# The fifth and sixth columns of the feed-forward up-projection in PSUM banks 5 and 6, and the norm's sum over partitions inside the fifth

## The chip, the cores and the metric

The kernel runs on one core of a Trainium2 chip. The metric is the device time of one execution in microseconds (us); the number reported is the median of several runs.

## The reference, cut to what matters

Two layers, each with a feed-forward sublayer, a mixer (windowed attention beside a gated recurrence) and another feed-forward sublayer. `x` has 512 rows of 1024 features; the hidden width `D_FF` is 2816. All data are float32.

```python
def rms_norm(x, gain):
    y = xf * lax.rsqrt(jnp.mean(xf * xf, axis=-1, keepdims=True) + NORM_EPS)
    return (y * gain).astype(x.dtype)

def swiglu(h, w_up, w_down):
    gate, up = jnp.split(h @ w_up, 2, axis=-1)
    return (jax.nn.silu(gate) * up) @ w_down

for layer in range(DEPTH):
    h = rms_norm(x, g[0])
    x = x + 0.5 * rms_norm(swiglu(h, w_ffn_in[layer, 0], w_ffn_out[layer, 0]), g[1])
    ...
    h = rms_norm(x, g[4])
    x = x + 0.5 * rms_norm(swiglu(h, w_ffn_in[layer, 1], w_ffn_out[layer, 1]), g[5])
```

## The kernel before, in words

Activations lie transposed: features on the 128 partitions (8 tiles, index k), the 512 rows along the free dimension. Every large product is made of three TensorE passes over split operands: high weight by high activation, high weight by low activation, low weight by high activation. WHI and WLO are the two parts of a weight, HHI and HLO those of the normed input, UHI and ULO those of the hidden activations.

**Weights.** They come as one stream of chunks of 128 x 1024 values, in the order of use. Each chunk goes through a ring of four slots: SP loads it into RAW, ScalarE makes WHI (`split_hi`, line 466), GpSimd subtracts WLO = RAW - WHI (`split_lo`, line 390), TensorE uses it and frees the slot. On ScalarE and GpSimd these splits stand in program order among the other work of the engine, by hand: a split comes no earlier than what stands ahead of it. `w_split` counts chunks that GpSimd has finished, `w_used` those that TensorE has used, and SP loads the next chunk into a RAW slot when `w_split` says that it is free.

**A feed-forward sublayer.** The up-projection has 44 columns of 128 output features, gate and up in turn; two columns make one tile of the hidden activations. The first four columns are done together by `four` (line 795), with k outermost, while the input is still being made: a high pass as HHI arrives (lines 781, 782) and a low pass as HLO arrives (line 789), into banks 0 to 3. Their weights are chunks c0 to c0+3, and column 5 is chunk c0+4, column 6 chunk c0+5, column 7 chunk c0+6. From column 5 on, a loop takes four columns an iteration, one chunk each of 24 matmuls (`chunk`, line 746; lines 760 to 762), into banks 0 to 3 in turn. Before each column TensorE waits with `bank_free` (line 766) for VectorE to have taken the bank's earlier contents.

**The norm.** The gain is multiplied into HHI and HLO; the factor 1/rms of a row, R, is multiplied in later, when VectorE takes a bank (`take`, line 1083; line 1091). ScalarE squares the tiles of X, GpSimd adds them into SS, TensorE sums SS over the partitions with a matrix of ones into bank 4 ("the total", line 810, placed by `pre_total` after the low pass of k = 4), and ScalarE makes R of it with Ln and Exp (`rsqrt_mean`, lines 483 and 485, at the end of `pre`, line 497). In ScalarE's program this is followed by the load of the table for Silu (line 610) and then by the body of the first two tile columns:

```python
act.wait_ge(pre_sum, g + 1)
rsqrt_mean(R[:], bank[4][:], D_MODEL).then_inc(pre_r, 1)
...
act.preload_act_table_set("silu_and_others")
...
elif b == 0:
    split_hi(L, c0 + 5)
```

The splits of c0+6 and c0+7 come after this first body (line 616, 617 with i = 1). VectorE's body takes gate (TMP) and up (UB), multiplies UB by the Silu of TMP (line 1208), and subtracts for ULO (line 1212); ScalarE applies Silu (line 622) and writes UHI (line 627).

Banks 4 to 7 are used for temporaries when X is updated ahead of a sublayer (`TEMPS`, line 100; lines 1155 and 1159), for the totals, and for the last column of the down projection. `x_ready` counts the finished parts of X.

The kernel has four feed-forward sublayers (`ffn`, lines 605, 884 and 1192). The first differs: its X is loaded, and TensorE reaches the total before GpSimd has finished SS.

Of the kernel before, what the change touches and what calls it, by code (L numbers as in the profile page):

```python
# [38 lines left out]
FT = D_FF // P  # L39
# [14 lines left out]
for _m in HALVES:  # L54
# [5 lines left out]
RAW_SLOTS, SPLIT_SLOTS, PROJ_BANKS, SQ_SLOTS = 4, 4, 4, 2  # L60
# [25 lines left out]
LAYER_JOBS = J_DOWN1 + KT  # L86
# [3 lines left out]
HALF = SEQ // 2  # L90
HALVES_OF = [slice(0, HALF), slice(HALF, SEQ)]
SPLIT_TILES = 4
TOTAL_AFTER = 4

INPUT_PARTS = [(k, w) for w in HALVES_OF for k in range(SPLIT_TILES)] + \
    [(k, slice(0, SEQ)) for k in range(SPLIT_TILES, KT)]
FIRST_PARTS = [(k, slice(0, SEQ)) for k in range(KT)]
XT = len(INPUT_PARTS)
# [69 lines left out]
def build_program(nc, xT, stream, params, sinks, rel_bias, one_hot, masks, out):  # L168
    with ExitStack() as ctx:
# [7 lines left out]
        HHI = sb("HHI", [P, KT, SEQ], F32R)  # L177
        HLO = sb("HLO", [P, KT, SEQ], F32R)
# [47 lines left out]
        bank = [ctx.enter_context(nc.psum_tensor(f"bank{n}", [P, SEQ], F32)) for n in range(4)]  # L226
# [13 lines left out]
        proj_free = sem("proj_free")  # L240
# [18 lines left out]
        x_ready = sem("x_ready")  # L259
# [205 lines left out]
        def _(act):  # L465
# [77 lines left out]
            def down(L, s, c0, j0, per, k_outer=False):  # L543
# [50 lines left out]
                if g < LAST:  # L594
                    high(g + 1, 0)
                    split_hi(L, c0 + KT * per + 1)
                    for p in range(1, SPLIT_TILES):
                        high(g + 1, p)
# [6 lines left out]
            def ffn(L, s):  # L605
                c0, j0, c1, j1 = ((C_UP0, J_UP0, C_DOWN0, J_DOWN0), None, (C_UP1, J_UP1, C_DOWN1, J_DOWN1))[s]
                f = s // 2
                act.preload_act_table_set("natural_log_exp_and_others")
                pre(L, s, c0)
                act.preload_act_table_set("silu_and_others")  # L610

                def body(i, first):
                    for b in range(2):
                        n = (L * 2 + f) * FT + i * 2 + (b + 1)
                        if not first:
                            split_hi(L, c0 + 2 * b + 2, i, 4)
                            split_hi(L, c0 + 2 * b + 3, i, 4)
                        elif b == 0:
                            split_hi(L, c0 + 5)

                        act.wait_ge(proj_free, L * LAYER_JOBS + i * 4 + (j0 + 2 * b + 1 + PROJ_BANKS))
                        act.activation(TMP[:], TMP[:], ACT.Silu).then_inc(silu_ready, 1)  # L622
                        act.wait_ge(u_ready, n)
                        if first and b == 0:
                            act.wait_ge(setup_dma, 80)
                        u = UHI[:, b, :] if first else UHI[:, bass.ds(i * 2 + b, 1), :].rearrange("p a n -> p (a n)")
                        act.activation(u, UB[:], ACT.Copy).then_inc(u_hi, 1)  # L627
                body(0, True)
                with act.Fori(1, FT // 2) as i:
                    body(i, False)  # L630
                act.preload_act_table_set("natural_log_exp_and_others")
                down(L, s, c1, j1, DOWN_CHUNKS)
# [112 lines left out]
        def _(pe):  # L745
            def chunk(L, c, tiles, hi, lo, b, i=0, per=0, h_sem=None, h_value=None,
                      ready=True, done=True, signal=w_used, w=None, rhs_w=None):

                slot = c % SPLIT_SLOTS
                assert per % SPLIT_SLOTS == 0  # L750

                if ready:
                    pe.wait_ge(w_split, L * LAYER_CHUNKS + i * per + (c + 1 + RAW_SLOTS))
                dst = bank[b][:] if w is None else bank[b][:, w]
                for at, k, first, last in tiles:
                    if h_sem is not None:
                        pe.wait_ge(h_sem, h_value + (k + 1))
                    lhs = slice(at * P, at * P + P)
                    rhs_hi, rhs_lo = (a[:, k, :] if rhs_w is None else a[:, k, rhs_w] for a in (hi, lo))
                    pe.matmul(dst, WHI[:, slot, lhs], rhs_hi, start=first, stop=False)  # L760
                    pe.matmul(dst, WHI[:, slot, lhs], rhs_lo, start=False, stop=False)  # L761
                    ins = pe.matmul(dst, WLO[:, slot, lhs], rhs_hi, start=False, stop=last)  # L762
                if done:
                    ins.then_inc(signal, 1)
# [5 lines left out]
            FULL = [(k, k, k == 0, k == KT - 1) for k in range(KT)]  # L770
# [24 lines left out]
            def four(L, g, c0, order, after_low):  # L795

                for p, (k, w) in enumerate(parts_of(g)):
                    pe.wait_ge(h_hi, hi_part(g, p))
                    four_high(L, c0, k, HHI, order, w, p == 0, p // 2 + 1 if g == 0 and p in (0, 2) else 0)
                    if g == 0 and p == 3:  # L800
                        pe.wait_ge(rel_dma, 16 * 2)
                        pe.matmul(bank[6][0:HEADS, 0:RELS], rel_sb, oh_sb, start=True, stop=True).then_inc(setup_pe, 1)
                for k in range(KT):
                    pe.wait_ge(h_lo, g * KT + (k + 1))
                    four_low(c0, k, order)
                    after_low(k)
# [5 lines left out]
            def pre_total(L, s):  # L812

                def at(k):
                    if k == TOTAL_AFTER:
                        total(SS[:], 4, (sq_free, L * LAYER_SQ + (Q_PRE[s] + KT + SQ_SLOTS)), pre_sum)
                return at
# [66 lines left out]
            def ffn(L, s):  # L884
                c0, j0, c1, j1 = ((C_UP0, J_UP0, C_DOWN0, J_DOWN0), None, (C_UP1, J_UP1, C_DOWN1, J_DOWN1))[s]
                bank_free(L, j0 + 2)
                g = L * 3 + s
                four(L, g, c0, (0, 1, 2, 3), pre_total(L, s))
                with pe.Fori(1, FT // 2) as i:
                    for n in range(4):  # L890
                        bank_free(L, j0 + n, i, 4)
                        chunk(L, c0 + n, FULL, HHI, HLO, n, i, 4)
                down(L, s, c1, j1, FT, UHI, ULO, (u_lo, (L * 2 + s // 2) * FT))
# [188 lines left out]
        def _(dve):  # L1082
            def take(L, c, dst, src, i=0, per=0, scale=True, four=None):


                if four is not None and four[1] < 3:
                    dve.wait_ge(four_full, L * 12 + four[0] * 3 + (four[1] + 1))
                else:
                    dve.wait_ge(w_used, L * LAYER_CHUNKS + i * per + (c + 1 + SPLIT_SLOTS))
                if scale:  # L1090
                    return dve.tensor_tensor(dst, src, R[:], ALU.mult)  # L1091
                return dve.tensor_copy(dst, src)  # L1092
# [16 lines left out]
            def temp(p):  # L1109

                if p >= 2 * SPLIT_TILES:
                    return bank[TEMPS[p]][:]
# [34 lines left out]
            def pre(L, s):  # L1147
# [3 lines left out]
                for batch in BATCHES if g > 0 else []:  # L1151
                    if batch[0] in (0, SPLIT_TILES):
                        dve.wait_ge(post_r, 2 * (g - 1) + batch[0] // SPLIT_TILES + 1)
# [38 lines left out]
            def ffn(L, s):  # L1192
                c0, j0, c1, j1 = ((C_UP0, J_UP0, C_DOWN0, J_DOWN0), None, (C_UP1, J_UP1, C_DOWN1, J_DOWN1))[s]
                pre(L, s)

                def body(i, first):
                    for b in range(2):
                        n = (L * 2 + s // 2) * FT + i * 2 + (b + 1)
                        if not (first and b == 0):
                            dve.drain()  # L1200

                        for g, dst in enumerate((TMP, UB)):
                            j = 2 * b + g
                            take(L, c0 + (3 if first else j), dst[:], bank[j][:], i, 4,
                                 four=(3 * (s // 2), j) if first else None).then_inc(proj_free, 1)
                        dve.drain()
                        dve.wait_ge(silu_ready, n)
                        dve.tensor_tensor(UB[:], UB[:], TMP[:], ALU.mult).then_inc(u_ready, 1)  # L1208
                        dve.wait_ge(u_hi, n)
                        hi, lo = ((a[:, b, :] if first else a[:, bass.ds(i * 2 + b, 1), :].rearrange("p a n -> p (a n)"))  # L1210
                                  for a in (UHI, ULO))
                        dve.tensor_tensor(lo, UB[:], hi, ALU.subtract).then_inc(u_lo, 1)  # L1212
                body(0, True)
                with dve.Fori(1, FT // 2) as i:
                    body(i, False)
                down(L, s, c1, j1, DOWN_CHUNKS)

            def mixer(L):
# [172 lines left out]
            first, second = HALVES_OF  # L1391
# [112 lines left out]
```

## Time and profile before

| | |
|---|---|
| median of 3 runs | 1951.98 us (1951.89 to 1952.05) |
| span of the profiled execution, from first to last instruction | 1950.2 us |
| TensorE busy (matmul) | 1921.5 us, 99% of the span |
| VectorE, ScalarE, GpSimd busy | 694.2, 694.0 and 870.7 us |
| mean granted TensorE clock | 0.997 |

The profile gives no time of its own execution beside its span; the span is 1.8 us under the median of the runs. A matmul's record of 128 x 512 lasts about 390 ns, while matmuls start 0.227 us apart: they overlap in the pipeline, so a group's end is its last start and that record's length. "Idle before" names the wait that an engine had ahead of a row.

### The profile page before, as it was taken

To read this page: it belongs to the slowest core of one execution; us is meant where nothing else is said; L and a number is where in the kernel's file an instruction comes from. 1 tells how busy PE (TensorE), PEld (TensorE's weight loads), DVE (VectorE), ACT (ScalarE), POOL (GpSimd) and SP (SyncE) were. 2 spreads that over 40 slices of the span, in tenths; PEclk is the share of its full clock that TensorE was granted. 3 is DMA by queue.
4 is the path that set the end of the run, shared out by engine and by line. 5 is a ranking of instruction groups with operands and counts; after the bars stand their busy time and mean duration, and the time that the engine had idled before them with its cause. 6 is when DMAs were issued, how large, how long until landed. Compare 5 with 4: busy or idle time off the path is not lost.

```text
span 1950.2 us, 29511 instructions
## 1 busy us (share of the span) xinstructions
PE 1921.5 (99%) x11306; PEld 1580.6 (81%) x11306; DVE 694.2 (36%) x1103; ACT 694.0 (36%) x1035; POOL 870.7 (45%) x409
## 2 busy tenths in 40 slices
PE   8999999999999999999999999999999999999997
PEld 6888888877778888888888888888777788888887
DVE  5222210376666322210162222105666672222103
ACT  5323232454545323232353232224554453222221
POOL 6444454453235443444454444455422354434452
PEclk9999999999999999999999999999999999999999
DMA  5332323231212222233222323232321123222231
GB/s 180 106 107 86 107 97 110 95 99 55 67 65 74 101 97 96 97 107 109 88 97 87 107 86 105 100 99 86 108 66 56 61 81 108 97 97 97 98 110 63
DMA packets 54329, 182.82 MB, mean 94 GB/s; under 512 B 6728, under 2 KB 10344, under 8 KB 54248
## 3 DMA queue, kind: packets, MB, share of 16 engines
q1 hardware_dynamic: 54248, 181.65, 27.6%
q8 instruction: 62, 1.02, 0.2%
q14 instruction: 19, 0.16, 0.0%
HBM read 179.14 MB, written 2.49 MB: 93 GB/s over the span
## 4 chain that ended last, share of the span: by engine, by line
PE 92%; DVE 5%; DVEq 1%; ACT 1%; POOLq 0%; issue 0%; DMA 0%; SPq 0%; POOL 0%; ACTq 0%
PE bank L760 26%; PE bank L762 26%; PE bank L761 26%; PE pair L931 2%; DVE HLO L1169 2%; PE bank L789 2%; PE bank L781 2%; PE bank L782 2%; PE pair L760 1%; PE pair L762 1%; PE pair L761 1%; DVE SM L1327 1%; PE pair L810 1%; DVE X L1159 1%; DVE pair L1107 0%
## 5 line engine op out<-in xcount | busy, mean ns | idle before, releaser
L395 POOL TENSOR_TENSOR WLO<-RAW,WHI 128x1024 fp32r<-128x1024 f32 (+1 forms) x334 | 790.4, 2386 | 1016.7 <-ACT WHI L474 847.5
L761 PE MATMUL bank<-HLO,WHI 128*128 128x512 f32 (+1 forms) x1632 | 632.2, 387 | 0.0
L760 PE MATMUL bank<-HHI,WHI 128*128 128x512 f32 x1568 | 620.5, 396 | 1.2 <-DVE TMP L1091 1.0
L762 PE MATMUL bank<-HHI,WLO 128*128 128x512 f32 x1568 | 610.7, 390 | 0.0
L474 ACT ACTIVATE WHI<-RAW 128x1024 fp32r<-128x1024 f32 (+1 forms) x334 | 335.5, 1038 | 82.2 <-PE bank L762 61.6
L761 PEld LDWEIGHTS bank<-HLO,WHI 128*128 128x128 f32 x1632 | 306.6, 188 | 60.4 <-issue 0.5
L760 PEld LDWEIGHTS bank<-HHI,WHI 128*128 128x128 f32 x1568 | 294.2, 188 | 67.2 <-issue 3.2
L762 PEld LDWEIGHTS bank<-HHI,WLO 128*128 128x128 f32 x1568 | 294.3, 188 | 61.9
L760 PE MATMUL bank<-UHI,WHI 128*128 128x512 f32 x616 | 242.7, 394 | 0.0
L762 PE MATMUL bank<-UHI,WLO 128*128 128x512 f32 x616 | 241.5, 392 | 0.0
L761 PE MATMUL bank<-ULO,WHI 128*128 128x512 f32 x616 | 239.0, 388 | 0.0
L627 ACT ACTIVATE UHI<-UB 128x512 f32 (+1 forms) x88 | 55.6, 632 | 467.8 <-DVE UB L1208 467.8
L1091 DVE TENSOR_TENSOR UB<-bank,R 128x512 f32<-128x512 f32 x88 | 60.8, 691 | 372.3 <-PE bank L762 372.3
L1092 DVE COPY Y<-bank 128x512 f32<-128x512 f32 x40 | 27.6, 690 | 386.1 <-PE bank L762 363.6
L762 PEld LDWEIGHTS bank<-UHI,WLO 128*128 128x128 f32 x616 | 115.6, 188 | 27.1
L761 PEld LDWEIGHTS bank<-ULO,WHI 128*128 128x128 f32 x616 | 115.6, 188 | 25.9
L760 PEld LDWEIGHTS bank<-UHI,WHI 128*128 128x128 f32 x616 | 115.8, 188 | 23.0
L559 ACT ACTIVATE SQ<-Y 128x512 f32<-128x512 f32 x40 | 25.3, 632 | 281.2 <-DVE Y L1092 281.2
L1091 DVE TENSOR_TENSOR TMP<-bank,R 128x512 f32<-128x512 f32 x88 | 60.9, 692 | 179.0 <-PE bank L762 168.9
L622 ACT ACTIVATE TMP<-TMP 128x512 f32<-128x512 f32 x88 | 55.6, 631 | 151.9 <-DVE TMP L1091 151.8
L1212 DVE TENSOR_TENSOR ULO<-UB,UHI 128x512 f32 (+1 forms) x88 | 60.9, 692 | 80.2 <-ACT UHI L627 80.2
L781 PE MATMUL bank<-HHI,WHI 128*128 128x256 f32 (+1 forms) x272 | 84.2, 334 | 3.5 <-ACT HHI L494 3.4
(203 smaller groups left out, 1832.5 us busy)
## 6 DMA issues: line engine op xcount, KB each, us to landing
RAW<-stream SPq DMA_DIRECT2D x335, 512.0 KB, 3.7
yT<-X SPq DMA_DIRECT2D x16, 128.0 KB, 1.8
X<-xT SPq DMA_DIRECT2D x3, 512.0 KB, 8.7
RAW<-stream SPq DMA_DIRECT2D x2, 256.0 KB, 3.3
X<-xT SPq DMA_DIRECT2D x2, 256.0 KB, 4.5
bias<-rel_scratch SPq DMA_DIRECT2D x4, 128.0 KB
rel_scratch<-SM SPq DMA_DIRECT2D x1, 382.0 KB
mask_sb<-masks SPq DMA_DIRECT2D x1, 256.0 KB, 8.8
```

What stands on the lines that cost most here:

```text
L395: pool.tensor_tensor(WLO[:, n, 0:cols], RAW[:, n, 0:cols], WHI[:, n, 0:cols], ALU.subtract)\
L474: act.activation(WHI[:, n, 0:cols], RAW[:, n, 0:cols], ACT.Copy).then_inc(w_hi, 1)
L622: act.activation(TMP[:], TMP[:], ACT.Silu).then_inc(silu_ready, 1)
L627: act.activation(u, UB[:], ACT.Copy).then_inc(u_hi, 1)
L760: pe.matmul(dst, WHI[:, slot, lhs], rhs_hi, start=first, stop=False)
L761: pe.matmul(dst, WHI[:, slot, lhs], rhs_lo, start=False, stop=False)
L762: ins = pe.matmul(dst, WLO[:, slot, lhs], rhs_hi, start=False, stop=last)
L781: pe.matmul(bank[j][:, w], WHI[:, slot, lhs], hi[:, k, w], start=start, stop=False)
L782: pe.matmul(bank[j][:, w], WLO[:, slot, lhs], hi[:, k, w], start=False, stop=False)
L789: ins = pe.matmul(bank[j][:], WHI[:, slot, lhs], HLO[:, k, :], start=False, stop=k == KT - 1)
L1091: return dve.tensor_tensor(dst, src, R[:], ALU.mult)
L1212: dve.tensor_tensor(lo, UB[:], hi, ALU.subtract).then_inc(u_lo, 1)
```

## The change

The first four columns are done in the order 2, 3, 0, 1, on TensorE, VectorE and ScalarE alike. Columns 5 to 8, one iteration of the loop until now, are written out ahead of it and go to banks 5, 6, 2 and 3. The first two wait for the end of the X updates (`x_ready`) in place of a take; the other two for the first and the second take. The total moves from the low pass of k = 4 into column 5, between its fourth and its fifth weight tile. The down projection's wait for the first ULO becomes a wait for the first two.

```diff
+FIRST_ORDER = (2, 3, 0, 1)
+SECOND_BANKS = (5, 6, 2, 3)
...
                 def body(i, first):
-                    for b in range(2):
-                        n = (L * 2 + f) * FT + i * 2 + (b + 1)
+                    for at in range(2):
+                        b = FIRST_ORDER[2 * at] // 2 if first else at
+                        n = (L * 2 + f) * FT + i * 2 + (at + 1)
                         if not first:
                             split_hi(L, c0 + 2 * b + 2, i, 4)
                             split_hi(L, c0 + 2 * b + 3, i, 4)
-                        elif b == 0:
+                        elif at == 0:
                             split_hi(L, c0 + 5)
...
-                        pe.wait_ge(h_sem, h_value + (k + 1))
+                        pe.wait_ge(h_sem, h_value + (max(k, 1) + 1))
...
-                four(L, g, c0, (0, 1, 2, 3), pre_total(L, s))
-                with pe.Fori(1, FT // 2) as i:
+                four(L, g, c0, FIRST_ORDER, lambda k: None)
+                for n in range(4):
+                    if n < 2:
+                        pe.wait_ge(x_ready, g * XT)
+                    else:
+                        bank_free(L, j0 + n, 1, 4, back=6)
+                    if n == 0:
+                        chunk(L, c0, FULL[:4], HHI, HLO, SECOND_BANKS[0], 1, 4, done=False)
+                        pre_total(L, s)(TOTAL_AFTER)
+                        chunk(L, c0, FULL[4:], HHI, HLO, SECOND_BANKS[0], 1, 4, ready=False)
+                    else:
+                        chunk(L, c0 + n, FULL, HHI, HLO, SECOND_BANKS[n], 1, 4)
+                with pe.Fori(2, FT // 2) as i:
                     for n in range(4):
                         bank_free(L, j0 + n, i, 4)
                         chunk(L, c0 + n, FULL, HHI, HLO, n, i, 4)
...
-                        for g, dst in enumerate((TMP, UB)):
-                            j = 2 * b + g
-                            take(L, c0 + (3 if first else j), dst[:], bank[j][:], i, 4,
+                            j = 2 * at + g
+                            take(L, c0 + (3 if first else j), dst[:], bank[banks[j]][:], i, 4,
                                  four=(3 * (s // 2), j) if first else None).then_inc(proj_free, 1)
...
-                body(0, True)
-                with dve.Fori(1, FT // 2) as i:
-                    body(i, False)
+                body(0, FIRST_ORDER, True)
+                body(1, SECOND_BANKS)
+                with dve.Fori(2, FT // 2) as i:
+                    body(i)
```

## Rows read from the trace of the kernel before

**Rows 1.** Chain of waits of the whole span, shares by engine

```profile
PE 92%; DVE 5%; DVEq 1%; ACT 1%; POOLq 0%; issue 0%; DMA 0%; SPq 0%; POOL 0%; ACTq 0%
```

**Rows 2.** Waits of TensorE: who for whom, us in total, times, longest

```profile
PE bank L789 <- DVE HLO L1169: 3.3, 3, 1.1
```

**Rows 3.** Timeline, second sublayer, TensorE: start us, us, what, [idle before <-releaser]

```profile
629.15 1.02 PE L810 MATMUL pair<-SS,ones 128*128 128x512 f32 x2
629.61 1.49 PE L789 MATMUL bank<-HLO,WHI 128*128 128x512 f32 x4
632.21 2.11 PE L789 MATMUL bank<-HLO,WHI 128*128 128x512 f32 x8 [1.10 <-DVE HLO L1169]
634.56 0.49 PE L760 MATMUL bank<-HHI,WHI 128*128 128x512 f32 x1 [0.24 <-DVE TMP L1091]
...
640.14 0.39 PE L760 MATMUL bank<-HHI,WHI 128*128 128x512 f32 x1
...
645.58 0.39 PE L760 MATMUL bank<-HHI,WHI 128*128 128x512 f32 x1
```

**Rows 4.** Timeline, second sublayer, ScalarE

```profile
630.21 0.69 ACT L483 ACTIVATE R<-pair,eps 128x512 f32<-128x512 f32 x1 [2.46 <-PE pair L810]
...
631.62 1.28 ACT L610 ACT_TABLE_LOAD   x1
632.91 1.06 ACT L474 ACTIVATE WHI<-RAW 128x1024 fp32r<-128x1024 f32 x1
634.46 0.64 ACT L622 ACTIVATE TMP<-TMP 128x512 f32<-128x512 f32 x1 [0.49 <-DVE TMP L1091]
```

**Rows 5.** Timeline, second sublayer, GpSimd

```profile
628.78 2.82 POOL L395 TENSOR_TENSOR WLO<-RAW,WHI 128x1024 fp32r<-128x1024 f32 x1
634.05 2.40 POOL L395 TENSOR_TENSOR WLO<-RAW,WHI 128x1024 fp32r<-128x1024 f32 x1 [2.44 <-ACT WHI L474]
642.25 2.40 POOL L395 TENSOR_TENSOR WLO<-RAW,WHI 128x1024 fp32r<-128x1024 f32 x1 [5.81 <-ACT WHI L474]
```

**Rows 6.** Timeline, second sublayer, VectorE

```profile
629.29 2.86 DVE L1169 SCALAR_TENSOR_TENSOR HLO<-X,par,HHI 128x512 fp32r<-128x512 f32 x1
...
635.13 1.87 DVE L1208 TENSOR_TENSOR UB<-UB,TMP 128x512 f32<-128x512 f32 x1
...
639.87 0.69 DVE L1208 TENSOR_TENSOR UB<-UB,TMP 128x512 f32<-128x512 f32 x1
```

**Rows 7.** DMA issues: out<-in engine op xcount, KB each, us to landing

```profile
RAW<-stream SPq DMA_DIRECT2D x335, 512.0 KB, 3.7
```

**Rows 8.** Timeline, first sublayer, GpSimd and VectorE

```profile
30.77 2.35 POOL L395 TENSOR_TENSOR WLO<-RAW,WHI 128x1024 fp32r<-128x1024 f32 x1
36.47 2.40 POOL L395 TENSOR_TENSOR WLO<-RAW,WHI 128x1024 fp32r<-128x1024 f32 x1 [3.35 <-ACT WHI L474]
37.19 2.23 DVE L1208 TENSOR_TENSOR UB<-UB,TMP 128x512 f32<-128x512 f32 x1
44.68 2.41 POOL L395 TENSOR_TENSOR WLO<-RAW,WHI 128x1024 fp32r<-128x1024 f32 x1 [5.81 <-ACT WHI L474]
```

**Rows 9.** Timeline, first sublayer, TensorE

```profile
28.50 0.39 PE L789 MATMUL bank<-HLO,WHI 128*128 128x512 f32 x1
30.86 1.73 PE L810 MATMUL pair<-SS,ones 128*128 128x512 f32 x2 [1.97 <-POOL SS L419]
36.63 0.49 PE L760 MATMUL bank<-HHI,WHI 128*128 128x512 f32 x1 [0.25 <-DVE TMP L1091]
...
47.62 0.39 PE L760 MATMUL bank<-HHI,WHI 128*128 128x512 f32 x1
```

**Rows 10.** TensorE's clock: windows (us, busy by engine, PEclk, DMA, GB/s), and one wait

```profile
6.84 0.47 PE L781 MATMUL bank<-HHI,WHI 128*128 128x512 f32 x1 [1.49 <-ACT HHI L494]
...
6.00:8.00 2.00, 1.16 (x5) 1.01 (x6) 0.75 (x1) 1.17 (x2) 0.76 (x1) 1.00 0.86 286
...
31.00:35.00 4.00, 4.00 (x9) 2.57 (x10) 0.00 (x0) 2.28 (x3) 2.12 (x1) 0.57 0.51 123
```

More of the change, by code:

```diff
@@ L617, in body @@
                             split_hi(L, c0 + 2 * b + 3, i, 4)
-                        elif b == 0:
+                        elif at == 0:
                             split_hi(L, c0 + 5)
-                        act.wait_ge(proj_free, L * LAYER_JOBS + i * 4 + (j0 + 2 * b + 1 + PROJ_BANKS))
+                        act.wait_ge(proj_free, L * LAYER_JOBS + i * 4 + (j0 + 2 * at + 1 + PROJ_BANKS))
                         act.activation(TMP[:], TMP[:], ACT.Silu).then_inc(silu_ready, 1)
                         act.wait_ge(u_ready, n)
-                        if first and b == 0:
+                        if first and at == 0:
                             act.wait_ge(setup_dma, 80)
@@ L1194, in ffn, with body @@
                 pre(L, s)
[L1196 to L1199, printed above, removed]
+                def body(i, banks=(0, 1, 2, 3), first=False):
+                    for at in range(2):
+                        b = banks[2 * at] // 2 if first else at
+                        n = (L * 2 + s // 2) * FT + i * 2 + (at + 1)
+                        if not (first and at == 0):
                             dve.drain()
                         for g, dst in enumerate((TMP, UB)):
-                            j = 2 * b + g
-                            take(L, c0 + (3 if first else j), dst[:], bank[j][:], i, 4,
+                            j = 2 * at + g
+                            take(L, c0 + (3 if first else j), dst[:], bank[banks[j]][:], i, 4,
                                  four=(3 * (s // 2), j) if first else None).then_inc(proj_free, 1)
```

## The prediction, made before the changed kernel was run

> **What bounds the kernel now.** I began with the chain of waits: nine tenths of the span are TensorE itself [rows 1], so a microsecond in which TensorE has no work is a microsecond of the run, and one saved on another engine is worth nothing unless TensorE stood waiting for it. TensorE's own list of waits is short; its entry for this place is three waits of 1.1 us each for VectorE's HLO [rows 2], one in each feed-forward sublayer but the first. So I read the place where the first four columns end and the fifth begins, engine by engine, in the second sublayer (631 to 655 us). The third and fourth sublayers show the same rows 366.7 and 964.5 us later.
>
> TensorE there [rows 3]: the sum over partitions ("the total") starts at 629.15; four low-part matmuls of k = 5; a wait until 632.21 for HLO of k = 6; eight more; a wait until 634.56 for VectorE to take bank 0; then the columns: fifth at 634.56, sixth at 640.14, seventh at 645.58. From sixth to seventh is 5.44 us, 24 matmuls 0.227 apart. The fifth took 5.58: a column behind a wait costs 0.14 more.
>
> What matters most stands on the other engines. ScalarE waits for the total, ends the Ln at 630.90, makes R, loads the silu table, and only then, at 632.91, splits the weights of column 6 [rows 4]. GpSimd subtracts their low half from 634.05 to 636.45 and that of column 7 from 642.25 to 644.65 [rows 5]. TensorE needs these at 640.14 and 645.58. So the total has 3.69 us to spare for column 6 and only 0.93 us for column 7.
>
> **The change, part by part.**
>
> *Order of the first four columns (2, 3, 0, 1).* The same matmuls on the same data; VectorE and ScalarE follow in the same order. Cost 0. The wait for the second low half of U before the down projection is over some hundred microseconds before.
>
> *Fifth and sixth column in banks 5 and 6.* The fifth needs no take any more, only that X is complete, which the high pass has already waited for. It follows the last low-part matmul, whose record ends at 632.21 + 2.11 = 634.32 and which began 0.39 before [rows 3], at 633.93: so it starts at 634.15 in place of 634.56. GpSimd has its weights ready at 628.78 + 2.82 = 631.60 [rows 5], which hides that wait. Columns 7 and 8 wait in banks 2 and 3 for the first two takes, which come before their weights do.
>
> *The total leaves the low pass.* Its four followers end at 629.61 + 1.49 = 631.10; back to back they take 3 x 0.227 + 0.39 = 1.07, so they began at 630.03, and the total held TensorE for 0.88. Nothing is gained by its going: k = 6 waits for an HLO that VectorE ends at 629.29 + 2.86 = 632.15 [rows 6], and TensorE follows 0.06 later. The wait grows instead: k = 5 can start when its own HLO is done, about 629.4, and its record then ends near 630.5, so the gap is 1.7 in place of 1.10.
>
> *The total comes into the fifth column, after 12 matmuls.* It starts at 634.15 + 12 x 0.227 = 636.87 in place of 629.15: 7.72 later. Everything behind it on ScalarE moves by that: R, the table load, the splits of columns 6 and 7, which stand behind the wait in program order; and on GpSimd and VectorE what waits for those. Column 6 is ready at 636.45 + 7.72 = 644.17, and TensorE, which has the fifth done at 636.87 + 0.88 + 2.72 = 640.47, waits 3.8 us. It runs from 644.23 to 649.8. Column 7 is ready at 644.65 + 7.72 = 652.37 and starts at 652.43 in place of 645.58: 6.85 later, and 0.14 for its own restart. Per sublayer **+6.99**, three times **+20.97**. Behind it the columns run again: column 8 is ready at 642.25 + 2 x 2.40 + 7.72 = 654.8 and wanted at 658. The loads that SP issues behind these splits move too; the one for column 10 goes out at 644.2, takes some 3.7 [rows 7], and is split after 652.
>
> Does the 14.5 us from the total to column 7's weights stay? It holds a VectorE product (TMP x UB) that starts at 635.13 and takes 1.87, where the next one takes 0.69 [rows 6]. It ends 0.55 after GpSimd's subtraction; in the first sublayer it takes 2.23 and ends again 0.55 after GpSimd's [rows 8]. That is the pattern of being held until GpSimd is done. In the changed kernel Silu no longer waits 0.49 for its take [rows 4], but the product meets the same subtraction, so I keep the whole length. The low end: the product is not held and starts 0.49 sooner, 1.18 + 0.49 less in each of four sublayers, 6.7 less in all. The high end is the same chain with a slow clock ahead of it (first rival).
>
> The Trainium skill (SBUF — State Buffer, "SBUF: two separate sides") says that VectorE with two SBUF inputs and GpSimd hold their common ports one at a time, for a whole instruction. By that rule the 0.49 is lost again as I took it; by ports that shared their bandwidth the sum would be some 2 us less in all. The trace agrees with the rule.
>
> *First sublayer.* Now the total waits for GpSimd's last addition until 30.86, and ends, at a slow clock, at 32.59; the fifth column starts at 36.63, the seventh at 47.62 [rows 9]. Then: the low pass runs on without the total from 28.50 + 0.227 by 12 matmuls to 31.45; its weights for column 5 are ready at 30.77 + 2.35 = 33.12 [rows 8], and that is now what the total stands behind. Total: start 33.12 + 0.06 + 0.14 + 2.72 = 36.04, end 37.06 (1.02 at full clock), 4.47 later. Column 7 is ready at 44.68 + 2.41 + 4.47 = 51.56, starts at 51.62 in place of 47.62: **+4.14** with its restart.
>
> Sum: 20.97 + 4.14 = **+25.1 us**. The profile has only its span, 1950.2 us, 1.8 under the median of the runs; I add to the median: 1951.98 + 25.1 = **1977.1 us**.
>
> **Rivals.**
>
> *Slow clock in the lengthened gap.* In the first sublayer TensorE's clock fell from 2.4 GHz to 1.2 GHz after a gap of 1.97 [rows 9]: from 31 to 35 us the mean granted is 0.57, a loss of 4 x 0.43 = 1.72. A gap of 1.49 at the start left it at full speed [rows 10]. The new gaps ahead of the total are 1.7 (three) and 33.18 - 31.61 = 1.6 (first): between the two, a little nearer to 1.49, so I take no fall. If it falls, the total comes up to 1.72 later each time: 1977.1 + 6.9 = 1984.0. The same loss after the wait of 3.8 costs nothing: column 6 would end at 649.8 + 1.7 = 651.5, before column 7's weights.
>
> The Trainium skill (TensorE: Matmul & The Clock Gate, Part 1) says that the clock falls after idleness and that the point where it changes varies from run to run. By that each of the four gaps could fall or not, anywhere from 1977.1 to 1984.0.
>
> *Only column 6 late.* If ScalarE reached column 7's split while column 6 still ran, the loss would be 644.23 - 640.14 = 4.09 three times, 1.2 in the first (36.47 + 2.40 + 4.47 + 0.06 = 43.40 against 42.18), and 0.56 of restarts: 14.1, **1966.1**. It needs 2.6 us off the chain; against it, the products, copies and Silu between the two splits wait for each other in turn.
>
> *Not slower: the weights come in time.* If column 6 were ready by 640.47 and column 7 likewise, the fifth column would start 0.41 sooner and without its 0.14, and the total would cost its 0.88, which a wait covers now: +0.33 three times; the first sublayer would gain 36.63 - 33.18 - 0.88 = 2.57. Together -1.6: **1950.4**. That decides on whether column 6's split stands ahead of R on ScalarE. In the code and in [rows 4] it stands behind R and the table load.
>
> **How the numbers follow.** Forecast 0.68 (with its low end); slow clock 0.16; only column 6 late 0.08; in time 0.05; anything else 0.03. The range holds the first two: from 1977.1 - 6.7, about 1970, to 1984.5. Measurement tells about 0.2%, 3.9 us, from no change. Faster by that has no mechanism here: 0.02; same 0.05; slower 0.93.
>
> **What would show it.** In the changed kernel's trace, three of four sublayers alike: the total about 7.7 later relative to the high pass; TensorE idle some 3.8 before column 6 and some 2.6 (1.0 with a slow clock) before column 7, released by GpSimd's WLO; the wait for TMP gone; HLO's wait near 1.7; product at 1.9. Wrong, if TensorE has no WLO waits ahead of columns 6 and 7, or if waits of that kind stand and the time does not rise.

## The result, and the profile after

The changed kernel takes 1979.12 us, the median of 4 runs (1977.26 to 1980.9), against 1951.93 for the kernel before: a ratio of 1.0141, with an interval of 1.0128 to 1.0153, or 27.2 us more. The forecast was 25.1 more. The profiled execution is the longest of the four, 1980.9 us with a span of 1978.5; in span it lies 28.3 above the profiled execution of before (1950.2).

TensorE's own list of waits and the chain of waits of the changed kernel (us in total, times, longest; then shares of the span) answer to [rows 2] and [rows 1]:

```profile
PE pair L763 <- POOL WLO L397: 16.0, 5, 3.6
PE bank L792 <- DVE HLO L1183: 4.7, 3, 1.6
...
PE bank L763 <- POOL WLO L397: 2.9, 3, 1.1
```

```profile
PE 88%; issue 4%; DVE 2%; POOLq 2%; POOL 2%; ACT 1%; DMA 0%; DVEq 0%; SPq 0%; ACTq 0%
```

Two entries are new, both for GpSimd's WLO: "pair" is a column in bank 5 or 6, "bank" one in bank 2. They make 18.9 us and are all at columns 5 to 7: column 5 in the first sublayer, column 6 in four, column 7 in all but the third, so the later loads of weights held up nothing behind them. HLO's entry has grown from 3.3 to 4.7. The waits for VectorE's TMP and, in the first sublayer, for SS are gone. TensorE's share of the chain fell from 92% to 88%.

The timeline of TensorE in the second sublayer (start, us, what, idle before) stands beside [rows 3]. First two more lines of the kernel before, the start of the low pass and of column 8, then the changed kernel:

```profile
624.62 4.70 PE L789 MATMUL bank<-HLO,WHI 128*128 128x512 f32 x20
...
651.02 0.39 PE L760 MATMUL bank<-HHI,WHI 128*128 128x512 f32 x1
```

```profile
628.84 6.01 PE L792 MATMUL bank<-HLO,WHI 128*128 128x512 f32 x24
636.43 3.39 PE L792 MATMUL bank<-HLO,WHI 128*128 128x512 f32 x8 [1.58 <-DVE HLO L1183]
639.62 0.63 PE L763 MATMUL pair<-HHI,WHI 128*128 128x512 f32 x1
...
642.71 1.02 PE L813 MATMUL pair<-SS,ones 128*128 128x512 f32 x2
...
650.09 0.47 PE L763 MATMUL pair<-HHI,WHI 128*128 128x512 f32 x1 [3.59 <-POOL WLO L397]
...
658.27 0.47 PE L763 MATMUL bank<-HHI,WHI 128*128 128x512 f32 x1 [0.89 <-POOL WLO L397]
...
663.82 0.39 PE L763 MATMUL bank<-HHI,WHI 128*128 128x512 f32 x1
```

The low pass begins at 628.84 here and at 624.62 before, so 4.22 is to be taken off each time to compare. The total starts 13.87 us after the low pass's start, where it was 4.53; column 6 waits 3.59 and column 7 0.89.

What TensorE waits for, on ScalarE, GpSimd and VectorE in the same stretch, beside [rows 4 to 6]:

```profile
643.76 0.69 ACT L485 ACTIVATE R<-pair,eps 128x512 f32<-128x512 f32 x1 [11.79 <-PE pair L813]
...
645.17 1.28 ACT L612 ACT_TABLE_LOAD   x1
646.47 1.06 ACT L476 ACTIVATE WHI<-RAW 128x1024 fp32r<-128x1024 f32 x1
```

```profile
633.01 2.82 POOL L397 TENSOR_TENSOR WLO<-RAW,WHI 128x1024 fp32r<-128x1024 f32 x1
647.60 2.34 POOL L397 TENSOR_TENSOR WLO<-RAW,WHI 128x1024 fp32r<-128x1024 f32 x1 [11.77 <-ACT WHI L476]
655.74 4.74 POOL L397 TENSOR_TENSOR WLO<-RAW,WHI 128x1024 fp32r<-128x1024 f32 x2 [5.80 <-ACT WHI L476]
```

```profile
648.07 2.42 DVE L1223 TENSOR_TENSOR UB<-UB,TMP 128x512 f32<-128x512 f32 x1 [1.60 <-ACT TMP L625]
...
653.35 0.69 DVE L1223 TENSOR_TENSOR UB<-UB,TMP 128x512 f32<-128x512 f32 x1
```

ScalarE stands 11.79 us for the total, where it stood 2.46; only then come R, the table and, at 646.47, the split of column 6. GpSimd, whose next work is that split's low half, stands 11.77. From the start of the total to the end of column 6's WLO are 7.23 us (649.94 - 642.71), before 7.30. The product is held as before: it ends 0.55 after GpSimd's subtraction (650.49 against 649.94).

The first sublayer, beside [rows 9]:

```profile
33.31 0.47 PE L763 MATMUL pair<-HHI,WHI 128*128 128x512 f32 x1 [1.67 <-POOL WLO L397]
...
36.15 1.02 PE L813 MATMUL pair<-SS,ones 128*128 128x512 f32 x2
...
51.73 0.47 PE L763 MATMUL bank<-HHI,WHI 128*128 128x512 f32 x1 [1.12 <-POOL WLO L397]
```

Column 5 now waits 1.67 for its weights. The total starts at 36.15 (forecast 36.04) and column 7 at 51.73 (forecast 51.62).

Where the 28.3 us came from can be added up. From the start of the low pass to the start of column 8 the kernel before took 28.86 us in the first sublayer and 26.40 in each other. The changed kernel's profile has 33.05, 34.98, 33.39 and 35.02: +4.2, +8.6, +7.0 and +8.6, together 28.4. The third sublayer is the forecast's +6.99 to the hundredth, but partly by luck, as is told below. The 1.6 more in the second and fourth is TensorE's clock. Windows of the changed kernel (us, busy by engine, PEclk, DMA, GB/s; PEclk is the granted clock as a share of 2.4 GHz) show it beside [rows 10]:

```profile
630.00:640.00 10.00, 8.30 (x29) 6.08 (x28) 7.04 (x5) 1.39 (x2) 5.67 (x3) 0.85 0.16 52
...
651.00:654.00 3.00, 3.00 (x8) 2.34 (x7) 2.62 (x4) 0.78 (x2) 0.00 (x0) 0.50 0.50 175
...
1010.00:1020.00 10.00, 8.41 (x35) 6.30 (x34) 3.46 (x4) 2.46 (x3) 1.12 (x1) 1.00 0.15 55
1610.00:1620.00 10.00, 8.29 (x29) 6.11 (x28) 7.07 (x5) 1.41 (x2) 5.70 (x3) 0.83 0.15 52
```

After the gap of 1.58 for HLO the clock fell to 1.2 GHz in the second and fourth sublayers (10 x 0.15 = 1.5 and 10 x 0.17 = 1.7 lost), ahead of the total and so of everything behind it; after the same gap in the third it stayed at 2.4. Between 651 and 654, inside column 6, it is 1.2 GHz too, but here column 6 ends ahead of column 7's weights all the same.

In the third sublayer column 6 just fails to do so. Its clock is low for longer (0.54 on average from 1023 to 1030), and it takes 8.23 us, from 1023.77 to 1032.00, in place of 5.44. GpSimd's two subtractions for columns 7 and 8, and the start of column 7:

```profile
1029.42 4.77 POOL L397 TENSOR_TENSOR WLO<-RAW,WHI 128x1024 fp32r<-128x1024 f32 x2 [5.79 <-ACT WHI L476]
```

```profile
1032.00 0.44 PE L763 MATMUL bank<-HHI,WHI 128*128 128x512 f32 x1
```

Column 7 follows column 6 without a wait, some 0.2 after its weights are done (1029.42 and half of 4.77); the second sublayer's starts 0.16 after its own (658.27, against 655.74 and half of 4.74). So the slow column ended just when the late weights came, and cost under 0.1 here.

### The profile page after: what moved, and what is told of

Same layout as the page of the kernel before. It is cut to its first block, busy times and chain, and to the rows that moved or that the text cites. A ratio compares the mean times of both kernels' runs of the same rounds, so it can differ in the third digit from the quotient of the medians.

```text
span 1978.5 us, 29443 instructions
## 1 busy us (share of the span) xinstructions
PE 1932.7 (98%) x11306; PEld 1587.5 (80%) x11306; DVE 701.5 (35%) x1103; ACT 693.5 (35%) x1035; POOL 871.2 (44%) x409
## 4 chain that ended last, share of the span: by engine, by line
PE 88%; issue 4%; DVE 2%; POOLq 2%; POOL 2%; ACT 1%; DMA 0%; DVEq 0%; SPq 0%; ACTq 0%
PE bank L763 25%; PE bank L765 25%; PE bank L764 25%; POOLq L414 2%; PE pair L945 2%; PE pair L763 1%; POOL WLO L397 1%; PE pair L765 1%; PE pair L764 1%; PE bank L784 1%; PE bank L792 1%; PE bank L785 1%; DVE SM L1343 1%; PE pair L813 1%; PE pair L1053 0%
## 5 line engine op out<-in xcount | busy, mean ns | idle before, releaser
L764 PE MATMUL bank<-HLO,WHI 128*128 128x512 f32 (+1 forms) x1568 | 607.2, 387 | 0.0
L763 PE MATMUL bank<-HHI,WHI 128*128 128x512 f32 x1504 | 595.3, 396 | 3.1 <-POOL WLO L397 2.9
L765 PE MATMUL bank<-HHI,WLO 128*128 128x512 f32 x1504 | 586.0, 390 | 0.0
L764 PEld LDWEIGHTS bank<-HLO,WHI 128*128 128x128 f32 x1568 | 294.5, 188 | 58.1 <-issue 0.5
L763 PEld LDWEIGHTS bank<-HHI,WHI 128*128 128x128 f32 x1504 | 282.2, 188 | 66.2 <-DVE UB L1105 4.1
L765 PEld LDWEIGHTS bank<-HHI,WLO 128*128 128x128 f32 x1504 | 282.3, 188 | 59.2
L561 ACT ACTIVATE SQ<-Y 128x512 f32<-128x512 f32 x40 | 25.3, 632 | 281.3 <-DVE Y L1106 281.3
```

## The experiments

Theory: the total's place sets the time. ScalarE's splits of the following columns stand behind the wait for it, so each microsecond that it comes later is a microsecond for column 7 once the slack is gone. Rivals: the banks or the order cost something of their own; column 6 alone is late; the clock makes most of the loss. All diffs are against the changed kernel.

**The total back in the low pass, all else as changed.**

```diff
-                four(L, g, c0, FIRST_ORDER, lambda k: None)
+                four(L, g, c0, FIRST_ORDER, pre_total(L, s))
...
-                        pre_total(L, s)(TOTAL_AFTER)
```

> The total is back in the low pass behind k = 4; the order 2, 3, 0, 1 and banks 5, 6, 2, 3 stay. Theory (the loss is the total's lateness, handed on through ScalarE's program to the weights of columns 6 and 7): no wait for WLO ahead of columns 6 and 7, column 5 follows the low pass without its wait for a take, 0.41 + 0.14 less in each of three sublayers and about 0.25 in the first: some 1950 us. Rival (the new banks or the new order cost the time): it stays near 1979. Between the two, some 1965, if both have a share.

Measured: 1949.76 us (1948.96 to 1951.17) against 1951.42, ratio 0.9992 (0.9983 to 1.0001). The whole loss is gone, so it comes from the total's place and from nothing else in the change. TensorE in the second sublayer:

```profile
628.02 1.02 PE L813 MATMUL pair<-SS,ones 128*128 128x512 f32 x2
628.48 1.49 PE L792 MATMUL bank<-HLO,WHI 128*128 128x512 f32 x4
631.08 2.11 PE L792 MATMUL bank<-HLO,WHI 128*128 128x512 f32 x8 [1.10 <-DVE HLO L1182]
633.02 0.39 PE L763 MATMUL pair<-HHI,WHI 128*128 128x512 f32 x1
```

Column 5 follows the low pass without a wait and column 8 comes 25.85 after the low pass's start, 0.55 sooner than before. That is what banks 5 and 6 give: the 0.41 and the 0.14 that the prediction worked out.

**The total between the low pass and column 5, and behind all of column 5.** The second edit:

```diff
-                        chunk(L, c0, FULL[:4], HHI, HLO, SECOND_BANKS[0], 1, 4, done=False)
+                        chunk(L, c0, FULL, HHI, HLO, SECOND_BANKS[0], 1, 4)
                         pre_total(L, s)(TOTAL_AFTER)
-                        chunk(L, c0, FULL[4:], HHI, HLO, SECOND_BANKS[0], 1, 4, ready=False)
```

The first has the whole `chunk` after `pre_total` instead.

> The changed kernel, with the total between the low pass and column 5: 2.72 us earlier than in the changed kernel, 5.0 later than before. Theory (each microsecond of the total's lateness beyond 0.93 is one of column 7's): 4.3 more than before in three sublayers, 0.6 less in the first: 1964, and up to 1.7 more per sublayer where the clock falls in the wait of 2.6 ahead of column 7, so 1964 to 1971. Rival (the place inside column 5, or the banks, costs the time): near 1979.

> The changed kernel, with the total behind the whole of column 5: 12 matmuls, 2.72 us, later than in the changed kernel. Theory (each microsecond of lateness is one of column 7's): 2.7 more in each of four sublayers, 1979.1 + 10.9 = 1990, give or take 2 for the clock. Rival (the loss is saturated, or comes from the split column 5): 1979 to 1982.

Measured: 1969.27 us (1968.96 to 1970.43), ratio 1.0092 (1.0077 to 1.0108), and 1989.82 us (1989.01 to 1990.3) against 1951.65, ratio 1.0196 (1.018 to 1.0211). Both as expected. The wait for column 6 by the total's place, one line of each timeline, first between, then behind:

```profile
641.04 0.47 PE L763 MATMUL pair<-HHI,WHI 128*128 128x512 f32 x1 [0.94 <-POOL WLO L397]
```

```profile
1030.60 0.76 PE L763 MATMUL pair<-HHI,WHI 128*128 128x512 f32 x1 [6.35 <-POOL WLO L397]
```

It is 0.94, 3.59 in the changed kernel, and 6.35: steps of 2.65 and 2.76, one half of a column (12 x 0.227 = 2.72) each. From the early total to the last place the total moves 10.4 us in each of the last three sublayers (from 4.53 to 14.96 behind the low pass's start) and 8.0 in the first (from 6.74 to 14.72), 39.3 in all, and the time moves 40.1: close to one for one. The first version's 5 us above 1964 are the slow clock that the expectation allowed for: the clock fell once in each of the last three sublayers (0.76 on average from 649 to 656, 0.84 from 1004 to 1015, 0.79 from 1625 to 1633, some 1.7 lost each time).

**Only column 6's split ahead of the wait for the total, on ScalarE.**

```diff
                 split_hi(L, c0 + 4, cols=cols)
+                if s != 1:
+                    split_hi(L, c0 + 5)
                 act.wait_ge(pre_sum, g + 1)
...
-                        elif at == 0:
-                            split_hi(L, c0 + 5)
```

> The changed kernel, with ScalarE's split of column 6's weights ahead of its wait for the total. Theory: the wait ahead of column 6 goes, but column 7's weights still stand behind R, Silu and two products, so that wait stays and grows; the product is no longer held by GpSimd, so the chain is shorter by about 2.7 us; GpSimd's earlier subtraction may hold VectorE's last HLO by 1.6 us. 4.2 to 5.9 more than before in three sublayers and 1.3 in the first: 1966 to 1971. Rival (column 6's split alone is the cause): 1950 to 1952.

Measured: 1983.26 us (1981.87 to 1988.58), ratio 1.016 (1.0145 to 1.0176). A miss, and upward. The profiled execution is the longest of the four (1988.58) and has the lowest mean clock (0.988; the others 0.991 and 0.992). Its timelines of TensorE, GpSimd and VectorE show what came as expected and what did not:

```profile
636.00 1.19 PE L792 MATMUL bank<-HLO,WHI 128*128 128x512 f32 x4 [1.58 <-DVE HLO L1183]
638.78 2.08 PE L792 MATMUL bank<-HLO,WHI 128*128 128x512 f32 x4 [1.58 <-DVE HLO L1183]
...
645.25 1.02 PE L813 MATMUL pair<-SS,ones 128*128 128x512 f32 x2
...
658.11 0.62 PE L763 MATMUL bank<-HHI,WHI 128*128 128x512 f32 x1 [3.64 <-POOL WLO L397]
```

```profile
632.58 5.60 POOL L397 TENSOR_TENSOR WLO<-RAW,WHI 128x1024 fp32r<-128x1024 f32 x2
```

```profile
649.67 0.69 DVE L1223 TENSOR_TENSOR UB<-UB,TMP 128x512 f32<-128x512 f32 x1 [0.65 <-ACT TMP L625]
```

What was expected happened: column 6 has no wait, the product takes 0.69 with no subtraction beside it, and from the total to column 7 are 12.86 us in place of 15.56. But GpSimd's two subtractions now run back to back while VectorE makes the last two HLO, so TensorE waits 1.58 twice, and the total comes 16.84 after the low pass's start (13.87 in the changed kernel). Of these 2.97 us 1.58 are the second wait; most of the rest is the clock, which fell further behind it (0.70 on average from 634 to 645.25). And column 7 takes 7.16 at the fallen clock (5.55 in the changed kernel, restart included), with no wait behind it to absorb that. In this sublayer: 2.97 - 2.70 + 1.6 = +1.9. The expectation had priced the second wait (1.6) and left out the clock.

**The splits of columns 6, 7 and 8 ahead of the wait.**

```diff
+                if s != 1:
+                    for n in range(5, 8):
+                        split_hi(L, c0 + n)
                 act.wait_ge(pre_sum, g + 1)
...
-                body(0, True)
...
+                body(0, True, (False, False))
+                body(1, split=(False, True))
...
```

> The changed kernel, with ScalarE's splits of columns 6, 7 and 8 all ahead of its wait for the total. Theory: no wait for WLO behind column 5; the late total costs nothing but its 0.88 on TensorE and what GpSimd's earlier subtraction does to the last HLO (0 to 1.65 in three sublayers); the first sublayer gains 2.6: 1950.4 to 1955.4. Rival (a late R itself holds TensorE, through takes that come late): 1960 or more, with waits for TMP or UB ahead of columns 7 to 9.

Measured: 1962.05 us (1959.63 to 1963.4), ratio 1.0052 (1.0037 to 1.0067). The direction held, the size missed: no WLO wait is left behind column 5, and 17 of the 27 us are back. The rest is again HLO, together with the clock that falls behind its waits. TensorE's list of waits, and a window of the second sublayer:

```profile
PE bank L794 <- DVE HLO L1185: 8.8, 6, 1.6
```

```profile
630.00:640.00 10.00, 9.10 (x27) 6.45 (x26) 2.19 (x1) 1.90 (x3) 6.80 (x3) 0.67 0.58 179
```

Six waits where the changed kernel has three; in the second sublayer column 5 starts 12.23 after the low pass's start (9.94 before) and, at the fallen clock for a part, takes 7.54. The second wait for HLO is 0.90, 1.56 and 1.58 in the three sublayers, within the 0 to 1.65 that was expected. What was not priced is the clock. It is 0.67 on average over these 10 us of the second sublayer, 0.77 over 15 in the third (1000 to 1015) and 0.89 over 15 in the fourth (1602 to 1617): at most 3.3, 3.4 and 1.6 us lost, less what of it fell into the waits. Column 8 comes 4.25, 4.7 and 3.8 later than before there. The rival named with the expectation, waits for TMP and UB, did not come. In the first sublayer, whose HLO is long done by then, the edit gains: column 8 comes 26.44 after the low pass's start, 2.4 sooner than before the change.

**Spare matmuls, whose results nothing reads, in the HLO gap, then in all the new waits.** The second edit:

```diff
+                def spare(n):
+                    for _ in range(n):
+                        pe.matmul(bank[7][:], HHI[:, 0, 0:P], HHI[:, 1, :], start=True, stop=True)
+
+                def fill(k):
+                    if k == (5 if g > 0 else 7):
+                        spare(5)
+                four(L, g, c0, FIRST_ORDER, fill)
...
+                        if n < 3:
+                            spare((0, 12, 7)[n])
```

> The changed kernel, with five spare matmuls into bank 7 behind k = 5 of the low pass in the second to fourth sublayer, so that TensorE is not idle for 1.58 while it waits for HLO; they add to the work and their result is not used. Theory (the clock falls in some of these gaps and delays the total by up to 1.7): no slow clock ahead of the total, 1976 to 1977.5, and runs within 1 us of each other in place of 3.6. Rival (the two microseconds above the forecast are from elsewhere): 1979 and the same spread, or more by 1.1 in each of the three.

> The changed kernel, with spare matmuls in all of TensorE's new waits: five behind k = 5 (in the first sublayer behind k = 7), twelve ahead of column 6, seven ahead of column 7; their results are not used. They add work only where TensorE waits. Theory (without a slow clock the sum of the prediction holds as it stands): no slow clock from the low pass to column 8 in any of the four sublayers, some 1976.5, runs within 1.5 us. Rival (the 2 us above the forecast and the spread have nothing to do with the clock): 1979 and a spread of 3 to 4.

Measured for the first: 1979.3 us (1977.69 to 1980.97), ratio 1.0144 (1.0128 to 1.016): neither lower nor steadier. In its profiled run, the lowest, the clock fell in none of the three HLO gaps; what the others lost, no profile tells. For the second, which fills the first sublayer's gap and the waits of columns 6 and 7 as well: 1977.6 us (1977.2 to 1977.74) against 1951.64, ratio 1.0133 (1.0116 to 1.015); mean clock 0.998. That is as steady as expected and 1.1 above the 1976.5. Its second sublayer and two windows:

```profile
640.99 1.02 PE L813 MATMUL pair<-SS,ones 128*128 128x512 f32 x2
...
648.33 0.50 PE L763 MATMUL pair<-HHI,WHI 128*128 128x512 f32 x1 [0.83 <-POOL WLO L397]
...
656.52 0.50 PE L763 MATMUL bank<-HHI,WHI 128*128 128x512 f32 x1 [0.83 <-POOL WLO L397]
```

```profile
640.00:650.00 10.00, 9.17 (x39) 6.88 (x38) 4.23 (x4) 4.82 (x6) 2.39 (x1) 1.00 0.06 13
650.00:660.00 10.00, 9.17 (x41) 7.24 (x40) 7.71 (x9) 6.21 (x8) 5.92 (x3) 1.00 0.25 93
```

With the clock at 2.4 GHz from the low pass to column 8 in all four sublayers, column 7 comes 15.53 after the total and the kernel still loses 26.0. So the late weights are the loss, and the clock only adds to it.

**The changed kernel once more, beside the one above.**

> The changed kernel itself, beside the one before it in the list, for its spread: 1979.1, with runs from 1977 to 1981.

Measured: 1977.63 us (1977.07 to 1978.37), ratio 1.0134 (1.0117 to 1.0151): 1.5 less than in the first measurement. TensorE's second sublayer in this execution:

```profile
636.54 2.12 PE L792 MATMUL bank<-HLO,WHI 128*128 128x512 f32 x8 [1.58 <-DVE HLO L1183]
...
641.23 1.02 PE L813 MATMUL pair<-SS,ones 128*128 128x512 f32 x2
...
648.61 0.77 PE L763 MATMUL pair<-HHI,WHI 128*128 128x512 f32 x1 [3.60 <-POOL WLO L397]
```

The same gap of 1.58, and eight matmuls behind it in 2.12 in place of 3.39: no fall, here and in the other two. Column 8 comes +4.23, +7.06, +7.03 and +7.00 later than before, 25.3 in all (span: 25.5). Column 6 still runs at 1.2 GHz for a part; that it costs next to nothing, the filled kernel bears out, which has no such stretch and is no faster (1977.6).

**Early total where it is free, and splits ahead where they are free.** In sublayers 2 to 4 the total goes back to the low pass; in the first it stays in column 5, with the splits of columns 6 to 8 ahead of ScalarE's wait.

```diff
+                if g == 0:
+                    for n in range(5, 8):
+                        split_hi(L, c0 + n)
...
-                four(L, g, c0, FIRST_ORDER, lambda k: None)
+                four(L, g, c0, FIRST_ORDER, pre_total(L, s) if g > 0 else lambda k: None)
...
```

A second version also moves, in the first sublayer, column 5's split and subtraction ahead of the last two squares and additions:

```diff
+                    if k == 5 and L == 0 and s == 0:
+                        split_lo(L, c0 + 4)
...
+                    if k == (5 if g == 0 else KT - 1):
+                        split_hi(L, c0 + 4, cols=cols)
...
```

> The total back behind k = 4 in the second to fourth sublayer; in the first it stays inside column 5, and there ScalarE splits columns 6 to 8 ahead of its wait for it. Theory: the kernel with the early total (1949.8) less what the first sublayer gains (column 8 starts 1.6 sooner, 50.3 against 51.9 in the two traces): some 1948. Rival (the first sublayer's gain is taken back by late takes): 1949.8 or more.

> The same, and in the first sublayer the split of column 5 goes ahead of the last two squares on ScalarE and the last two additions on GpSimd, so that TensorE does not wait 1.7 for it. Theory: 1.7 less than the hybrid, some 1946.4. Rival (the additions then come too late for the total in column 5, or column 6's weights do): the same as the hybrid or more.

Measured: 1947.79 us (1947.28 to 1948.29), ratio 0.998 (0.9971 to 0.9989), and 1945.9 us (1945.26 to 1946.87), ratio 0.9972 (0.9961 to 0.9983), both against 1951.65. The second beats both kernels. Its first sublayer on TensorE:

```profile
23.73 7.42 PE L804 MATMUL bank<-HLO,WHI 128*128 128x512 f32 x32
30.99 0.39 PE L775 MATMUL pair<-HHI,WHI 128*128 128x512 f32 x1
...
33.71 1.02 PE L825 MATMUL pair<-SS,ones 128*128 128x512 f32 x2
```

The gap of 1.97 for SS [rows 9] and the slow clock behind it are gone: column 8 comes 24.48 after the low pass's start in place of 28.86, 4.4 sooner, and three times 0.55 come on top: 6.0, measured 5.75.

## Why the prediction was right, point by point

- *The chain from the total to column 7's weights* was the forecast, and it is what happened: waits for WLO ahead of column 6 in all four sublayers and ahead of column 7 in three. The first is 3.59 idle, 3.76 from where the next matmul could have started (646.10 + 0.227), which is how the forecast counts its 3.8; the second is 0.89 behind a slowed column 6 (forecast 1.0). The total came 7.72 later in the third sublayer (12.25 behind the low pass's start, before 4.53), as forecast, and 9.34 in the second, behind the fallen clock. The term of +6.99 per sublayer measured 6.99 in the third, there with a slow column 6 in place of the wait, and 7.00 to 7.06 in the second measurement's profile; the first sublayer's +4.14 measured 4.2. Putting the total back (1949.76) and on (1989.82) shows the cause.
- *The total leaving the low pass gains nothing*, and the HLO wait grows: 1.58 for the 1.7 forecast.
- *Column 5 sooner by 0.41, and the order at no cost*: shown by the early total, 0.55 per sublayer.
- *The product held by GpSimd*: held, ending 0.55 after the subtraction. It was 2.42 long and not 1.9, because it began sooner behind the start of the same subtraction (0.47, before 1.08). Where the subtraction was moved away, it took 0.69. The Trainium skill (SBUF — State Buffer, "SBUF: two separate sides") has GpSimd and VectorE lock their common ports for a whole instruction; the trace agrees, by 0.69 against 2.42, and in two waits for HLO when two subtractions run in a row.
- *The slow clock* is where the size was off. The step that failed is "between the two, a little nearer to 1.49, so I take no fall": the gaps are 1.58 and not 1.7, and of three the clock fell after two in one execution (+1.6 each) and after none in another. So the rival of 0.16 was not another case but a part of the likeliest one, and 1977.1 the lower edge of the changed kernel's times (1977.07 to 1980.9 in eight runs) rather than their middle. That the clock makes the spread of the runs that were not profiled is argued from these two profiles and not shown: with every gap filled the median (1977.6) is that of the changed kernel measured beside it (1977.63).
- *The slow clock inside column 6 absorbed*: right, but only just. Column 6 took up to 2.8 us longer (8.23 against 5.44) where 1.72 was forecast, and in the third sublayer that took up the whole wait ahead of column 7. It stopped being absorbed as soon as the wait moved to column 7, in the kernel with column 6's split ahead.
- *Only column 6 late*, and *weights in time*, did not occur. The prediction's remark that the latter hangs on where the split stands on ScalarE was half the answer: with the splits ahead, the weights were in time, and HLO was late instead and the clock fell behind it (1962.05).

What stays open: why filling the HLO gaps alone left the median where it was, and what makes the spread of the runs that have no profile.

## What to carry to other kernels

When a short operation is moved later because its old place looks like a cost, follow its result through the program order of every engine that waits for it: here a wait for the total held back weight splits that had nothing to do with it, and the 0.88 us that it took on TensorE lay under another wait anyway. Moving the queued work ahead of the wait gave back the loss in full only where the engine that then ran sooner did not delay the one that TensorE was waiting for: in the first sublayer, and not in the other three. A lost microsecond in front of a wait is free up to the length of the wait, and the same one behind it is not, so a fallen clock has to be priced by where it falls.

## What the runs showed of the hardware that was not expected

The length of one gap doesn't decide whether TensorE's clock falls. It fell to 1.2 GHz after gaps of 1.58 (two of three in the first profile, none of three in the second) and 1.97 [rows 9]. In the kernel with the total between the low pass and column 5 it fell in two of the four columns 7, which follow waits of 2.45 to 2.47. And it didn't fall after a gap of 2.04 in the kernel with the early total, whose window shows:

```profile
30.00:36.00 6.00, 5.34 (x22) 4.10 (x23) 1.29 (x2) 4.08 (x5) 3.27 (x3) 1.00 0.35 84
```

The Trainium skill (TensorE: Matmul & The Clock Gate, Part 1) says that the point of change varies from run to run; the two profiles of the changed kernel agree and go further, for even whether the clock falls behind the same gap of 1.58 differs, worth up to 1.6 us each.
